# A decoder block on 8 cores: the rows for gate2 get homes of their own, and their sum moves with them

### What does this kernel compute?

```python
mod = jax.nn.silu(c) @ w_ada + b_ada                      # c: (8, 1024), w_ada: (1024, 6144)
shift1, scale1, gate1, shift2, scale2, gate2 = split(mod, 6)
h = rms_norm(x, norm1_pre) * (1.0 + scale1) + shift1      # x: (8, 4096, 1024)
z = h @ w_in                                              # (1024, 1536)
y_a = spatial_gating(z[..., :1024], w_spatial, b_spatial, ln_v_gain, ln_v_bias)
y_b = multiscale_pool(z[..., 1024:], w_pool, b_pool, pool_scale)
mix = concatenate([y_a, y_b], axis=-1) @ w_out
x = x + gate1 * rms_norm(mix, norm1_post)
h = rms_norm(x, norm2_pre) * (1.0 + scale2) + shift2
f = jnp.square(jax.nn.relu(h @ w_fc1)) @ w_fc2            # w_fc1: (1024, 4096), w_fc2: (4096, 1024)
x = x + gate2 * rms_norm(f, norm2_post)
```

### What does the change do?

The two biases that come as rows (for gate1 and gate2) are loaded early, into `tmp` and into `gp2`, which hold nothing yet. The eight units of gate2 are staged in four homes, none of them used twice: two in `fc2buf` (slots 8 and 9: the buffers of slabs 0 and 1, and of slabs 2 and 3) and two in the place of fc1's last quarter (slots 2 and 3). Before, they were the third x tile (slot 8) and slots 2, 3 and again 2. The sum runs from unit to unit, the accumulator moving along, and ends in unit 7. Its first four units are summed ahead of tile 0's steps, the other four after step 1. The bias is added to one partition of unit 0 by VectorE and no longer by TensorE. So slabs 0 and 1 are loaded once units 0 to 2 are summed, slabs 2 and 3 after unit 4, the third fc1 quarter behind them, the last fc1 quarter after gate2's reduction. The third x tile is loaded at once, and gp2's own data after the bias was added.

```diff
@@ -161,25 +161,22 @@
 
         scb = rl[:].rearrange("p a c -> p (a c)").rearrange("p (k m) -> p k m", k=8)
 
-        def bada_row(gate):
-
-            if gate == 0:
-                return fc2buf[0:1, 2, :, :].rearrange("p j n -> p (j n)").bitcast(F32)
-            return xb[0:1, 2, 1024:2048]
-
+
+        bada_row = tmp[0:1, :, :].rearrange("p a c -> p (a c)")
+        bada_row2 = gp2[0:1, :]
         mrow = pt[0:1, :, 0:256]
 
         def home8(slot):
 
-            if slot == 8:
-                return xb[:, 2, :]
+            if slot >= 8:
+                return fc2buf[:, 2 * slot - 16:2 * slot - 14, :, :].rearrange("p a j n -> p (a j n)").bitcast(F32)
             return fc1_flat[:, slot * 4096:(slot + 1) * 4096].bitcast(F32)
 
         def wa_stage(n):
             return home8(n % 8).rearrange("p (k c) -> p k c", c=256)
 
 
-        PAIR_HOME = ((4, 5, 6, 7), (0, 1, 2, 3), (8, 2, 3, 2))
+        PAIR_HOME = ((4, 5, 6, 7), (0, 1, 2, 3), (8, 9, 2, 3))
 
         def unit(v, k):
             return home8(PAIR_HOME[v][k // 2])[:, (k % 2) * 1024:(k % 2 + 1) * 1024]
@@ -258,8 +255,6 @@
         def sp_x_load(e, i):
             if i >= 3:
                 e.wait_ge(S["st_x%d" % (i % 3)], 32 * (i // 3))
-            elif i == 2:
-                e.wait_ge(S["p_red"], 3)
             e.dma_start(out=xb[:, i % 3, :].rearrange("p (s d) -> p s d", s=2),
                         in_=rows2(x_d, i)).then_inc(S["l_x%d" % (i % 3)], 16)
 
@@ -273,8 +268,8 @@
             slot = PAIR_HOME[v][j]
             if v < 2:
                 e.wait_ge(S["p_ada"], slot + 1 + (8 if v == 1 else 0))
-            elif j > 0:
-                e.wait_ge(S["d_unit"], (14, 16, 20)[j - 1])
+            elif slot < 8:
+                e.wait_ge(S["d_unit"], 8 + 2 * slot + 2)
             e.dma_start(out=home8(slot), in_=wadb_v[:, v, j, :]).then_inc(S["l_wa%d" % slot], 16)
 
         def sync_program(e):
@@ -289,7 +284,8 @@
             for n in range(3, 8):
                 sp_ada(e, n)
             e.dma_start(out=Bt[:].rearrange("p h t -> p (h t)"), in_=bspb_d[:, :]).then_inc(S["l_bt"], 16)
-            e.dma_start(out=bada_row(0), in_=bada_d[:, 0:1024]).then_inc(S["l_ba0"], 16)
+            e.dma_start(out=bada_row, in_=bada_d[:, 0:1024]).then_inc(S["l_ba0"], 16)
+            e.dma_start(out=bada_row2, in_=bada_d[:, 1024:2048]).then_inc(S["l_ba1"], 16)
             e.dma_start(out=gp1[:], in_=n1pb_d[:, :]).then_inc(S["l_g1"], 16)
             for n in range(8, NB):
                 sp_ada(e, n)
@@ -297,11 +293,11 @@
                 for j in range(4):
                     sp_late(e, v, j)
             sp_x_load(e, 1)
-            e.dma_start(out=gp2[:], in_=n2pb_d[:, :]).then_inc(S["l_g2"], 16)
             for j in range(4):
                 sp_late(e, 2, j)
-            e.wait_ge(S["d_unit"], 18)
-            e.dma_start(out=bada_row(1), in_=bada_d[:, 1024:2048]).then_inc(S["l_ba1"], 16)
+            sp_x_load(e, 2)
+            e.wait_ge(S["d_gb"], 1)
+            e.dma_start(out=gp2[:], in_=n2pb_d[:, :]).then_inc(S["l_g2"], 16)
             for i in range(NT):
                 for jp in range(16):
                     n = 16 * i + jp
@@ -310,7 +306,7 @@
                     sp_write_back(e, n)
                     if jp in (3, 4) and i > 0:
                         sp_store(e, i - 1, jp - 3)
-                    if jp == 6 and i + 2 < NT:
+                    if jp == 6 and i > 0 and i + 2 < NT:
                         sp_x_load(e, i + 2)
                 sp_slab(e, 16 * i + 18)
                 sp_slab(e, 16 * i + 19)
@@ -324,17 +320,14 @@
             if G >= 16 * NT or not from_host(G):
                 return
             slab_free(e, G)
-            if G == 2:
-
-                e.wait_ge(S["p_ada"], NB)
+            if G < 4:
+
+                e.wait_ge(S["d_unit"], 19 if G < 2 else 21)
             e.dma_start(out=fc2buf[:, G % 4, :, :], in_=slab_rows(fc2_d, G % 16)).then_inc(S["f2p%d" % (G % 4)], 16)
 
         def pool_fc1(e, c):
 
-            if c < 3:
-                e.wait_ge(S["p_red"], 1 if c < 2 else 2)
-            else:
-                e.wait_ge(S["d_unit"], 24)
+            e.wait_ge(S["p_red"], 1 if c < 2 else c)
             e.dma_start(out=fc1_sb[:, fc1_home(c), :, :].rearrange("p k n -> p (k n)"),
                         in_=fc1_v[:, c, :]).then_inc(S["l_fc1_%d" % c], 16)
 
@@ -361,15 +354,11 @@
                             in_=win_v[:, hh * 4:(hh + 1) * 4, :]).then_inc(S["l_win%d" % hh], 16)
             e.wait_ge(S["p_ada"], 7)
             e.dma_start(out=w_out_sb[:], in_=wout_d.rearrange("p (k n) -> p k n", k=8)).then_inc(S["l_wout"], 16)
-            e.wait_ge(S["p_ada"], NB - 1)
-            for G in range(2):
-                pool_slab(e, G)
             pool_mix(e, 0, 8)
             pool_fc1(e, 0)
             pool_fc1(e, 1)
-            pool_slab(e, 2)
-            pool_slab(e, 3)
-            pool_fc1(e, 2)
+            pool_slab(e, 0)
+            pool_slab(e, 1)
             for i in range(NT):
                 for jp in range(16):
                     n = 16 * i + jp
@@ -380,6 +369,10 @@
                                     op=ALU.mult).then_inc(S["g_hid"], 1)
                     if jp >= 2:
                         pool_slab(e, n + 2)
+                    elif n == 1:
+                        pool_slab(e, 2)
+                        pool_slab(e, 3)
+                        pool_fc1(e, 2)
                     if n == 3:
                         pool_fc1(e, 3)
                     if i + 1 < NT:
@@ -487,7 +480,7 @@
                 for k in range(8):
                     e.matmul(ps[:, bank, 0:256], lhsT=scb[:, k, :], rhs=wa_stage(n)[:, k, :], start=(k == 0), stop=False)
                 e.wait_ge(S["l_ba0"], 16)
-                e.matmul(ps[:, bank, 0:256], lhsT=ones[0:1, :], rhs=bada_row(0)[:, at:at + 256],
+                e.matmul(ps[:, bank, 0:256], lhsT=ones[0:1, :], rhs=bada_row[:, at:at + 256],
                          start=False, stop=True).then_inc(S["p_ada"], 1)
                 return
             for k in range(8):
@@ -509,7 +502,7 @@
         def pe_late(e, v):
 
             e.wait_ge(S["d_unit"], 8 * v + 8)
-            acc = unit(v, 0)
+            acc = unit(v, 0 if v < 2 else 7)
             if v < 2:
                 e.wait_ge(S["d_mc"], 1)
                 col0 = CH_COL[LATE[v]]
@@ -517,11 +510,12 @@
                     ins = e.matmul(ps[:, 0, col0 + j:col0 + j + 1], lhsT=acc[:, j * 128:(j + 1) * 128], rhs=ones[:, 0:1],
                                    start=True, stop=True)
             else:
-                e.wait_ge(S["l_ba1"], 16)
+
+                e.wait_ge(S["a_t2"], 1)
+                e.wait_ge(S["d_t2"], 1)
                 for hf in range(2):
-                    cols = slice(hf * 512, (hf + 1) * 512)
-                    e.matmul(ps[:, MB[hf], :], lhsT=ones[:, :], rhs=acc[:, cols], start=True, stop=False)
-                    ins = e.matmul(ps[:, MB[hf], :], lhsT=ones[0:1, :], rhs=bada_row(1)[:, cols], start=False, stop=True)
+                    ins = e.matmul(ps[:, MB[hf], :], lhsT=ones[:, :], rhs=acc[:, hf * 512:(hf + 1) * 512],
+                                   start=True, stop=True)
             ins.then_inc(S["p_red"], 1)
 
         def pe_fold(e, k):
@@ -899,12 +893,27 @@
                 slot = PAIR_HOME[v][k // 2]
                 e.wait_ge(S["l_wa%d" % slot], 16 * home_loads(slot, v, k // 2))
                 if k == 0:
-                    ins = e.tensor_scalar(out=unit(v, 0), in0=unit(v, 0), scalar1=scv[:, 0:1], scalar2=None, op0=ALU.mult)
-                else:
-                    e.wait_ge(S["d_unit"], 8 * v + k)
-                    ins = e.scalar_tensor_tensor(out=unit(v, 0), in0=unit(v, k), scalar=scv[:, k:k + 1], in1=unit(v, 0),
-                                                 op0=ALU.mult, op1=ALU.add)
-                ins.then_inc(S["d_unit"], 1)
+                    e.tensor_scalar(out=unit(v, 0), in0=unit(v, 0), scalar1=scv[:, 0:1], scalar2=None,
+                                    op0=ALU.mult).then_inc(S["d_unit"], 1)
+                    continue
+                e.wait_ge(S["d_unit"], 8 * v + k)
+                if v == 2 and k == 1:
+                    e.wait_ge(S["d_gb"], 1)
+                e.scalar_tensor_tensor(out=unit(v, 0 if v < 2 else k), in0=unit(v, k), scalar=scv[:, k:k + 1],
+                                       in1=unit(v, 0 if v < 2 else k - 1), op0=ALU.mult, op1=ALU.add).then_inc(S["d_unit"], 1)
+
+        def dve_gate2_bias(e):
+
+            e.wait_ge(S["l_ba1"], 16)
+            e.wait_ge(S["d_unit"], 17)
+            e.tensor_tensor(out=unit(2, 0)[0:1, :], in0=unit(2, 0)[0:1, :], in1=bada_row2, op=ALU.add).then_inc(S["d_gb"], 1)
+
+        def dve_gate2(e):
+            e.wait_ge(S["l_g2"], 16)
+            e.wait_ge(S["p_red"], 3)
+            for hf in range(2):
+                cols = slice(hf * 512, (hf + 1) * 512)
```

(19 more changed lines are left out.)

### What did one profiled run look like?

How to read it: one execution, slowest core, us unless ns; L and a number is a source line. 1 busy time by engine, 2 the same in 40 slices (tenths; PEclk the granted TensorE clock), 3 DMA queues, 4 the chain that set the end, 5 groups by cost and what they waited for, 6 DMA issues and landing times.

```text
span 1383.8 us, 26778 instructions; the slowest of 8 cores (1374.2 to 1383.8 us)
## 1 busy us (share of the span) xinstructions
PE 1289.6 (93%) x8738; PEld 859.2 (62%) x8882; DVE 715.0 (52%) x1909; ACT 514.3 (37%) x1123; POOL 357.9 (26%) x360
## 2 busy tenths in 40 slices
PE   5893479999999999999999999999999999999996
PEld 1462246666767676766667676767676766767674
DVE  1357323646546564646474655556465646455421
ACT  0111212535344343425253534434352535353321
POOL 1010113443333323222222222232222222222231
PEclk9885668999999999999999999999999999999998
DMA  9999985899979686644445453535354443544353
GB/s 224 292 282 236 203 168 77 142 174 150 190 153 197 129 196 147 189 123 142 148 122 165 126 153 122 168 108 164 118 173 126 140 153 120 157 135 121 118 176 105
DMA packets 89755, 219.03 MB, mean 158 GB/s; under 512 B 5906, under 2 KB 6162, under 8 KB 85780
## 3 DMA queue, kind: packets, MB, share of 16 engines
q1 hardware_dynamic: 72180, 174.16, 41.2%
q0 software_dynamic: 17440, 43.16, 21.5%
HBM read 235.29 MB, written 25.17 MB: 188 GB/s over the span
## 4 chain that ended last, share of the span: by engine, by line
PE 90%; DMA 4%; DVE 3%; issue 2%; ACT 0%; SPq 0%; DVEq 0%; POOL 0%; ACTq 0%; POOLq 0%
PE ps L593 32%; PE ps L472 31%; PE ps L452 8%; PE ps L426 4%; PE ps L416 4%; PE ps L432 4%; DMA fc_sb<-wada 2%; PE ps L401 2%; PE ps L494 1%; DMA fc_sb<-wadb 1%; PE ps L488 1%; DVE fc_sb L905 1%; DMA fc2buf<-w_fc 1%; PE ps L440 1%; DVE xb L905 1%
## 5 line engine op out<-in xcount | busy, mean ns | idle before, releaser
L593 PE MATMUL ps<-hP,fc_sb 128*128 128x256 bf16 x4096 | 489.9, 275 | 4.2 <-ACT hP L618 4.2
L379 POOL TENSOR_TENSOR hid<-rl 128x512 bf16<-128x512 f32 x256 | 273.6, 1069 | 794.2 <-ACT rl L708 788.7
L472 PE MATMUL ps<-fc2buf,hid 128*128 128x512 bf16 x1936 | 468.3, 381 | 7.2 <-POOL hid L379 0.8
L593 PEld LDWEIGHTS ps<-hP,fc_sb 128*128 128x128 bf16 x4096 | 402.3, 99 | 92.3 <-issue 7.0
L472 PEld LDWEIGHTS ps<-fc2buf,hid 128*128 128x128 bf16 x2048 | 200.5, 98 | 194.0 <-issue 9.3
L708 ACT ACTIVATE rl<-ps 128x512 f32<-128x512 f32 x256 | 153.5, 600 | 389.3 <-PE ps L593 386.5
L452 PE MATMUL ps<-w_out_sb,yT 128*128 128x512 bf16 x496 | 118.3, 388 | 8.4 <-DVE tmp L860 7.4
L618 ACT ACTIVATE hP<-ps,mc 128x128 bf16<-128x128 bf16 x256 | 92.9, 467 | 60.8 <-PE ps L401 51.2
L452 PEld LDWEIGHTS ps<-w_out_sb,yT 128*128 128x128 bf16 x512 | 50.7, 99 | 70.9 <-issue 14.3
L673 ACT ACTIVATE junk<-ps 128x512 bf16<-128x512 f32 x64 | 38.2, 597 | 145.4 <-PE ps L452 145.4
L757 DVE TENSOR_SCALAR hP<-ps,mc 128x128 bf16<-128x128 bf16 x256 | 67.5, 336 | 44.1 <-PE ps L401 43.0
(11 more groups left out here) (95 smaller groups left out, 1007.5 us busy)
## 6 DMA issues: line engine op xcount, KB each, us to landing
fc2buf<-fc2s SPq DMA_DIRECT2D x200, 512.0 KB, 4.4
fc2buf<-w_fc POOLq DMA_DIRECT2D x56, 512.0 KB, 8.0
xb<-x SPq DMA_DIRECT2D x16, 1024.0 KB, 8.0
out<-xb SPq DMA_DIRECT2D x32, 512.0 KB, 6.5
fc_sb<-wada SPq DMA_DIRECT2D x12, 1024.0 KB, 38.0
fc_sb<-wadb SPq DMA_DIRECT2D x11, 1024.0 KB, 21.9
fc_sb<-w_fc POOLq DMA_DIRECT2D x4, 2048.0 KB, 24.7
fc2s<-fc2buf SPq DMA_DIRECT2D x16, 512.0 KB, 7.5
```

Source lines behind the costliest of these rows:

```text
L379: e.tensor_tensor(out=hid[:, jp % 3, :], in0=rl[:, jp % 2, :], in1=rl[:, jp % 2, :], op=ALU.mult).then_inc(S["g_hid"], 1)
L472: ins = e.matmul(ps[:, 2 * s + hf, :], lhsT=hid[:, jp % 3, jj * T + s * 128:jj * T + (s + 1) * 128], rhs=fc2buf[:, sl, jj, hf * 512:(hf + ...
L593: ins = e.matmul(ps[:, FB[jp % 2], jj * T:(jj + 1) * T], lhsT=fc1_sb[:, fc1_home(jp // 4), k, (j % 8) * 128:(j % 8 + 1) * 128], rhs=h2T[:, ...
```

### How fast was the old version?

| | |
|---|---|
| median of 3 runs | 1386.11 us |
| profiled execution, its own time | 1385.53 us |
| its span on the slowest core (cores: 1374.2 to 1383.8) | 1383.8 us |
| PE busy | 1289.6 us, 93% of the span |
| DVE, ACT, POOL busy | 715.0 us (52%), 514.3 us (37%), 357.9 us (26%) |
| chain that ended last | PE 90%, DMA 4%, DVE 3%, issue 2% |
| span 0 to 200 us: DMA share by stretches | 0.93 to 1.03 |
| span 140 to 170: PE busy, granted clock | 13.93 of 30 us, 0.64 |
| span 170 to 200: PE busy, granted clock | 18.34 of 30 us, 0.56 |
| span 200 to 230: PE busy, granted clock, DMA share | 29.73 of 30 us, 0.81, 0.50 |
| span 260 to 400: granted clock, DMA share | 1.00, 0.84 to 1.01 |

### What happened to the run time?

Faster: a run takes 0.73% less time than it did.

The kernel after takes 1373.98 us (median of 20 runs), the kernel before 1386.69 us beside it: a ratio of 0.9927, 95% interval 0.9902 to 0.9951. That is faster by 0.73% (0.49 to 0.98); between the medians it is 12.7 us, or 0.92%.

A forecast was written before the change was run, and what follows sets the result against it. It took TensorE to bound the kernel nearly everywhere, but to sit idle 24.30 us before gate2's reduction. 28.4 us removed, less 9 for slab 0, less 2 for small waits and low clock, makes 17: 1369 us, between 1361 and 1380.

The forecast's parts named there:

- the wait of 24.30 us is due to the reused home, whose load leaves late, and goes away with it: Before gate2's reduction: TensorE idles 24.30 us as the last load's reused home must be emptied first; the change removes this.
- gate2's sum ends about 160 us: VectorE's sum of gate2: last two loads go out near 135 us, so it can end about 160 us.
- two pairs of bias matmuls, 4.1 us: TensorE's path at gate2's reduction: the change removes two pairs of bias matmuls, 2 x 2.07 us.
- slab 0 lands near 159 us, and the first w_fc2 product waits some 8 us: First w_fc2 product: slab 0, loaded behind two fc1 quarters, lands near 159 us; the product waits some 8 us.
- step 4 starts near 170 us: Start of step 4: near 170 us instead of 189.5 us.
- slabs 4 and 6 land just before they are wanted; 2 us for small waits and the low clock: Later steps: slabs 4 and 6 land just in time, most gain is kept; 2 us lost to small waits and low clock.

### Why the prediction came out as it did

The forecast was 1369 us (1361 to 1380) and faster; measured were 1373.98 us. Direction and range held. The gain was 12.7 us instead of 17, and the reason given for it was only partly the right one. (Until about 230 us TensorE's granted clock reaches only 0.81 on some cores and is back at 1.00 by about 200 us on others. They are called slower-clock and faster-clock cores here; the slower-clock ones end last and set the time. Core 0 is one in both profiles, 1383.8 us before and 1370.4 after. By the medians over many runs the change takes 13.4 us off the slower-clock cores, 1383.1 to 1369.7, and 13.8 off the others.)

**The main cause.** On core 0 TensorE reached step 4 of the first tile 17.3 us earlier, at 172.15 instead of 189.43 us. Its wait of 24.30 us for gate2's sum and the two pairs of bias matmuls behind it, 4.1 us, were gone; waits of 9.47 and 0.39 us for slabs 0 and 1 of w_fc2 took a part of that back. Two parts of the change were shown alone to give most of it. First, the third quarter of fc1's weights, wanted only at step 8, no longer runs ahead of gate2's last rows. With that one load moved behind gate2 in the kernel before, and no home changed, TensorE's wait fell from 24.30 to 15.77 us and the kernel took 1379.59 instead of 1385.92 us. Second, the bias matmuls left TensorE's path. With the bias alone moved to VectorE (and gp2's load with it) in the kernel before, the reduction took 3.55 us instead of 7.98, and the kernel took 1380.27 us. On the slower-clock cores, which set the time, the two give 6.3 and 4.8 us, 11.1 of the 13.4 us if they add. They were not run together, and on the faster-clock cores, where they give 9.5 and 7.2 us, they cannot add in full, as the whole change gives 13.8. Up to step 4 they make 8.5 and 4.4 of the 17.3 us; the other 4.4 have no run of their own.

**Step: the wait of 24.30 us is due to the reused home, whose load leaves late, and goes away with it.** The wait did go away, but the late start was only a part of the cause. The load also took 18.1 us, with 80% of the DMA engines' time taken by the casting queue (GpSimd's, which makes bf16 of the f32 weights); without the fc1 quarter beside it, it took 9.6 us, and 8.5 us of the wait were gone with the start as late as ever. The 15.77 us left of the wait are the late start and the load's own 9.6 us. The late start is not worth as much to the kernel: in the kernel after, with the last load made to leave at 156 us again, nearly as late as the reuse had made it (160.8), the kernel took 1373.19 us, no more than after. VectorE waited 10.88 us for the load, TensorE only 1.79, because slab 0 kept it waiting in the same time. Whether the new homes alone, with the fc1 quarter still early, would have given as much is not shown: neither that kernel nor the kernel after with only the quarter early again was run.

**Step: gate2's sum ends about 160 us.** It ended at 163.0 us on core 0, and TensorE did not wait for it.

**Step: two pairs of bias matmuls, 4.1 us.** Right: with the bias moved alone the reduction was 4.4 us shorter on a slower-clock core, and the slower-clock cores ended 4.8 us earlier.

**Step: slab 0 lands near 159 us, and the first w_fc2 product waits some 8 us.** Right in mechanism and nearly in size: it landed at 161.97 us on core 0, and the product waited 9.47 us there and 10.03 on core 4. The estimate rested on a price of 6.2 us of all engines for a megabyte on the casting queue and 3.0 on the other.

**Step: step 4 starts near 170 us.** 172.15 us on core 0, so 17.3 us were gained up to there and not 19.5. Beside the slab wait there were 0.39 us for slab 1, a start of step 0 1.6 us later, and a first product after the wait that took 3.50 us at a granted clock of 0.50 (1.2 GHz); in return the four matmuls of the reduction took 2.27 us at a clock of 0.81, where those of before took 4.1 at 0.50.

**Step: slabs 4 and 6 land just before they are wanted; 2 us for small waits and the low clock.** This is the term that was too small: from step 4 to the end core 0 lost 3.9 us. Slab 4 was waited for 2.12 us and slab 6 1.37 us, 3.5 in sum; with the 0.39 us for slab 1 and the 9.47 for slab 0 that makes 13.4 us of new waits where 28.4 us were taken away. The engines stay full until 217 us (share 1.04 from 200 to 217 us, 0.56 before). Of the 17.3 us at step 4, 13.4 are left at the end of core 0. The remaining 0.4 us was not traced.

**What bounds the stretch now.** On the faster-clock cores, what the DMA engines supply. With slabs 0 and 1 loaded early again, TensorE's wait of 11.3 us for slab 0 was gone on such a core, but gate2's rows landed later beside the slabs, 10.5 us of wait for gate2's sum stood in its place, and those cores ended at 1361.6 us against 1361.2. The slower-clock cores gained 3.4 us, and the kernel took 1368.59 us, so the kernel after is not the best of those tried. Slower-clock cores want their bytes later (slab 4 at 188.1 us on core 0 of after, at 178.2 on core 2) and waited less for it (2.12 and 5.83 us), but where the 3.4 us come from was not seen.

**The other parts.** With the third x tile loaded late again the kernel took 1372.91 us, as after. A second use of the early bias showed when the bias was left to TensorE and its row kept in gp2 until the reduction: gp2's own data then came so late that TensorE waited 10.80 us, and the kernel took 1380.52 us.

### What carries over to other kernels?

A wait for a load has two parts, when it could leave and how long it took. Before a late start is blamed, look at what shared the DMA engines while it ran; a large load issued early that is wanted late may be the cause, and moving it costs a few lines. Where the DMA engines are full, count their time for every load up to each point where TensorE wants something: taking away one wait brings only as much as they have room for before the next one.

### What was not expected of the hardware?

- The clock of 0.81 comes and goes by pairs of cores. In the profiled run of after, cores 0 and 1 had a mean of 0.960 and cores 2 and 3 of the same die 0.973; the two groups end 8.5 us apart, and the 0.81 lasts until about 230 us in both kernels, though TensorE is busy without a gap behind it (70.00 of the 70 us from 230 to 300 on core 0 of after). From 197 to 200 us, for example, cores 0 and 1 of after were granted 0.81 and cores 2 and 3 were granted 1.00. The levels elsewhere are 0.50 (1.2 GHz) and 1.00 (2.4 GHz). The Trainium skill, page "TensorE: Matmul & The Clock Gate", section "Part 1: The HAM clock gate", names a third state of 13/16 (81.2%) from a peak-current limit. The 0.81 agrees. By the page the limit takes a whole die and holds while the load lasts; these traces show pairs, and an end near 230 us, and for this kernel they decide.
- A load of 1.05 MB on one queue took 18.1 us beside 2.37 MB on the casting queue and 9.6 us beside 1.15 MB: it had 145 packets in the first case and 146 in the second, and the casting queue 349 and 601. So the casting queue's packets averaged 6.8 KB in the first case and 1.9 KB in the second, and whether the bytes beside the load or the size of their packets slowed it is not separated here.
- In 5 of the 20 runs of after the time was 1387.9 to 1390.5 us, no less than before. In each of these one pair of cores, at a mean clock of 0.95, ended some 17 us behind the slower-clock group. None of them was the profiled one, and the cause stays open. Three such times are in the ratio of the result; without them it would be 0.991 instead of 0.9927.
